# Hybrid decoder layer on eight cores: a fifteenth landing slot, another order of two PE steps, and residual rows turned on the core

## The edit

A fifteenth free slot is placed in SBUF (8 KB of each partition), and the scratch that the program sets aside for DMA is given as 2048 bytes. The first MLP unit lands in the new slot without a wait, and the waits of all others move on by one unit. PE turns the core's own rows after the values' block 2, and not ahead of it; scores and later blocks keep their order otherwise, with a block between each. The rows of x that the core owns are no longer loaded a second time: POOL copies them from the columns into `x_kept` (eight copies of 128 x 64), PE turns them after the weighted values, and ACT takes them out of PSUM into `xo`. The table of biases is loaded for 64 partitions, and copied from there to the other 64 by a DMA. ACT, and not SyncE, issues the first two LRU blocks.

```diff
 MASKED = -1e30
+ACT_BLOCKS = 2
 GAIN_ROWS = 16
...
-FREE_SLOTS, U_SLOTS = 14, 2
+FREE_SLOTS, U_SLOTS = 15, 2
 HI0, LO0 = FREE_SLOTS, FREE_SLOTS + U_SLOTS
...
 FRONT_SLOTS = (0, 2, 4, 6, 8, 9, 10, 11, 12, 13, 0, 2, 4, 5)
-MLP_SLOTS = (6, 7, 8, 9, 10, 11, 12, 1, HI0, LO0, 13, 3, HI0 + 1, LO0 + 1, 0, 2, 4, 5)
+MLP_SLOTS = (14, 6, 7, 8, 9, 10, 11, 12, 1, HI0, LO0, 13, 3, HI0 + 1, LO0 + 1, 0, 2, 4, 5)
 HI_SLOTS = {UNIT_XL: 1, UNIT_XL + 1: 3, UNIT_K: 5, UNIT_K + 1: 7, UNIT_V: 1, UNIT_V + 1: 3}
...
-def layer_kernel(nc, x_cols, x_own, lru_blocks, w_stream, params_in, gate_w_in, final_g,
+def layer_kernel(nc, x_cols, lru_blocks, w_stream, params_in, gate_w_in, final_g,
                  eye, bias_table, rope_table, out):
...
         row_scale = sb("row_scale", [P, SEQ])
+        x_kept = sb("x_kept", [P, KB, OWN])
...
         ROW_SUMS, OWN_SPREAD, SCALE_SPREAD = 4, 4, 5
-        OWN_TURN, SCORE_BANKS, WEIGHTED, SUM_BANKS = 4, (6, 7), 4, (5, 6)
+        OWN_TURN, SCORE_BANKS, WEIGHTED, SUM_BANKS, X_TURN = 4, (6, 7), 4, (5, 6), 7
         LRU_OUT, ATT_OUT, H_TURN, HALF_SUM, DOWN, UP_BANKS, UP_TURN = 0, 3, (7, 6), 3, 0, (1, 2), (4, 6)
...
         last_half_in = sem("last_half_in")
-        final_gain_in, gain_rows_in, xo_in = sem("final_gain_in"), sem("gain_rows_in"), sem("xo_in")
-        eye_in, params_sem, rope_in, bias_in, gate_w_sem = (
-            sem("eye_in"), sem("params_sem"), sem("rope_in"), sem("bias_in"), sem("gate_w_sem"))
+        final_gain_in, gain_rows_in = sem("final_gain_in"), sem("gain_rows_in")
+        x_copied, x_turned, xo_ready = sem("x_copied"), sem("x_turned"), sem("xo_ready")
+        eye_in, params_sem, rope_in, bias_rows_in, bias_in, gate_w_sem = (
+            sem("eye_in"), sem("params_sem"), sem("rope_in"), sem("bias_rows_in"), sem("bias_in"), sem("gate_w_sem"))
         out_stored = sem("out_stored")
...
                     sp.wait_ge(mlp_used, k - ring + 1)
-                elif k < 2:
+                elif 1 <= k < 3:
                     sp.wait_ge(k_summed, KEY_TILES)
-                elif k < 5:
-                    sp.wait_ge(qg_used, k - 1)
-                elif k == 5:
+                elif 3 <= k < 6:
+                    sp.wait_ge(qg_used, k - 2)
+                elif k == 6:
                     sp.wait_ge(own_summed, 1)
-                elif k < 10:
+                elif 7 <= k < 11:
                     sp.wait_ge(v_half, 1)
-                elif k < 14:
+                elif 11 <= k < 15:
                     sp.wait_ge(v_summed, KEY_TILES)
-                else:
-                    sp.wait_ge(out_used, k - 13)
+                elif k >= 15:
+                    sp.wait_ge(out_used, k - 14)
                 if n < UNITS - 1:
...
                 load_columns(kb)
-                load_lru_block(kb)
+                if kb >= ACT_BLOCKS:
+                    load_lru_block(kb)
             sp.dma_start(ident, eye).then_inc(eye_in, 16)
...
             sp.dma_start(gate_w[:, :, :, :], gate_w_in).then_inc(gate_w_sem, 16)
-            sp.dma_start(bias8[:, :], bias_table).then_inc(bias_in, 16)
+            sp.dma_start(bias8[0:OWN, :], bias_table).then_inc(bias_rows_in, 16)
             sp.dma_start(rope[:, :, :], rope_table).then_inc(rope_in, 16)
...
             load(UNIT_V + 1)
+            sp.wait_ge(bias_rows_in, 16)
+            sp.dma_start(bias8[OWN:P, :], bias8[0:OWN, :]).then_inc(bias_in, 16)
             sp.wait_ge(xl_summed, CB)
...
             load(UNIT_OUT + 3)
-            for k in range(10):
+            for k in range(11):
                 load_mlp(k)
             sp.wait_ge(prob_turned, PAIRS)
-            sp.dma_start(xo[:, :], x_own).then_inc(xo_in, 16)
             for hf in range(2):
...
                   .then_inc(gain_rows_in, 16)
-            for k in range(10, UNITS - UNIT_MLP):
+            for k in range(11, UNITS - UNIT_MLP):
                 load_mlp(k)
...
                 pool.wait_ge(x_in[kb], 16)
+                pool.tensor_copy(x_kept[:, kb, :], xt[:, kb, SEQ - OWN:SEQ]).then_inc(x_copied, 1)
                 pool.tensor_scalar(u_own[:, kb, :], xt[:, kb, SEQ - OWN:SEQ], params[:, PAR_N1_G + kb:PAR_N1_G + kb + 1], None, ALU.mult)\
...
                     last.then_inc(pv_done, 1)
+            def turn_x():
+                pe.wait_ge(x_copied, KB)
+                pe.wait_ge(prob_t_ready, PAIRS)
+                for i in range(CB):
+                    for hf in range(2):
+                        last = pe.matmul(bank(X_TURN)[half_of(hf), i * P:(i + 1) * P], x_kept[:, hf * CB + i, :], ident, start=True, stop=True)
+                last.then_inc(x_turned, 1)
...
             turn_keys(2)
+            values_of(range(2, 3))
             turn_own()
-            values_of(range(2, 3))
+            values_of(range(3, 4))
             scores(0)
-            values_of(range(3, 4))
+            values_of(range(4, 5))
             scores(2)
-            values_of(range(4, 6))
+            values_of(range(5, 6))
             turn_probs(0)
...
                 weighted_values(p)
+            turn_x()
             branch_sum(0, y_sq_done, lru_summed)
...
+            for kb in range(ACT_BLOCKS):
+                slot, cols = raw_slot(UNIT_XL), slice(kb * COLS, (kb + 1) * COLS)
+                act.dma_start(raw[slot][:, cols], lru_blocks[kb]).then_inc(xl_in[kb], 16)
             act.wait_ge(params_sem, 16)
...
                .then_inc(att_sq_done, 1)
+            act.wait_ge(x_turned, 1)
+            act.activation(xo[:, :], bank(X_TURN), ACT.Copy).then_inc(xo_ready, 1)
...
             dve.wait_ge(lru_rstd, 1)
-            dve.wait_ge(xo_in, 16)
+            dve.wait_ge(xo_ready, 1)
             dve.scalar_tensor_tensor(h_part[:, :], bank(LRU_OUT), rstd[:, LRU:LRU + 1], xo[:, :], ALU.mult, ALU.add).then_inc(h_part_ready, 1)
...
     own = np.concatenate([owned(core), owned(core)])
-    back = own[:, None] - keys[None, :]
+    back = owned(core)[:, None] - keys[None, :]
     count = sum(((back >= 0) & (back <= w) & (back % d == 0)).astype(np.float64) for w, d in ((128, 1), (512, 4), (2048, 16)))
...
     starts = (natural.reshape(TILES, P)[:, 0:2] != 0).astype(np.float32).reshape(1, -1)
-    bias = np.concatenate([bias, np.broadcast_to(starts, (P, 2 * TILES))], axis=1)
+    bias = np.concatenate([bias, np.broadcast_to(starts, (OWN, 2 * TILES))], axis=1)
     return columns, np.ascontiguousarray(bias), np.ascontiguousarray(rope)
...
         x_rows[at >= 0] = x[at[at >= 0]]
-        own = owned(core)
-        in_maps.append({"x_cols": np.ascontiguousarray(x_rows.T).reshape(KB, P, SEQ), "x_own": np.concatenate([x[own][:, :COLS], x[own][:, COLS:]], axis=0), **shared,
+        in_maps.append({"x_cols": np.ascontiguousarray(x_rows.T).reshape(KB, P, SEQ), **shared,
                         "bias_table": bias, "rope_table": rope})
-    nc = bacc.Bacc("TRN2", target_bir_lowering=False, num_devices=CORES)
+    nc = bacc.Bacc("TRN2", target_bir_lowering=False, num_devices=CORES, dynamic_dma_scratch_size=2048)
     in_maps = [{f"{n}_dram": v for n, v in m.items()} for m in in_maps]
```

## The computation

```python
u = rms_norm(h, norm1_g)
z = u @ w_in                                  # 1024 x 2560
q, k, v, xl, gl = split(z, 5)                 # 512 columns each
q, k = partial_rope(q), partial_rope(k)       # 8 heads of 64
attn = dilated_attention(q, k, v)             # causal, windows (128,1) (512,4) (2048,16)
lru = gelu(gl) * rg_lru(conv4(xl), gates, lambda)
mixed = concat([rms_norm(attn, attn_out_g), rms_norm(lru, lru_out_g)])
h = h + mixed @ w_out                         # 1024 x 1024
u = rms_norm(h, norm2_g)
f = square(relu(u @ w_mlp_up))                # 1024 x 4096
h = h + f @ w_mlp_down                        # 4096 x 1024
return rms_norm(h, final_g)
```

## Baseline

| | |
|---|---|
| time, median of 3 runs | 170.71 us (170.0 to 170.96) |
| the profiled execution: time; span of its slowest core | 171.33 us; 169.3 us |
| spans of the 8 cores | 166.0 to 169.3 us |
| mean granted TensorE clock of the cores | 0.979 to 0.992 |
| busy: PE, DVE, ACT, POOL | 154.9, 67.6, 68.1, 26.6 us |
| DMA: moved, mean rate | 51.86 MB, 306 GB/s |
| share of 16 DMA engines taken by the main queue | 92.2% |

### One profiled run, no edit

One profiled execution on the slowest core, in us unless ns is written; L12 is line 12 of the kernel. 1 busy time (PEld: TensorE's weight loads), 2 busy tenths in 40 slices (PEclk: granted clock), 3 DMA queues, 4 the chain that ended last, 5 costly groups with the idle time before them and its releaser, 6 DMA issues.

```text
span 169.3 us, 2017 instructions; the slowest of 8 cores (166.0 to 169.3 us)
## 1 busy us (share of the span) xinstructions
PE 154.9 (91%) x764; PEld 85.2 (50%) x764; DVE 67.6 (40%) x132; ACT 68.1 (40%) x107; POOL 26.6 (16%) x45
## 2 busy tenths in 40 slices
PE   7999999999999997899999899997699997999760
PEld 7988886865883264657854323332133222333110
DVE  1889937497379977689702500000000000000010
ACT  4598744419949999495350100210002001110011
POOL 1347502000100999200001101000000000000001
PEclk9999999999999999599999999999999999999997
DMA  3899999999999999988999999999999999999802
GB/s 88 258 318 333 328 321 328 358 343 346 337 283 319 337 327 317 354 292 271 275 306 317 319 354 343 348 332 336 379 310 346 350 337 358 337 348 338 262 35 62
DMA packets 10072, 51.86 MB, mean 306 GB/s; under 512 B 1360, under 2 KB 1744, under 8 KB 4560
## 3 DMA queue, kind: packets, MB, share of 16 engines
q1 hardware_dynamic: 9792, 51.42, 92.2%
q10 hardware_dynamic: 272, 0.33, 0.6%
HBM read 51.28 MB, written 0.26 MB: 304 GB/s over the span
## 4 chain that ended last, share of the span: by engine, by line
PE 41%; issue 38%; POOL 8%; ACT 7%; DVE 3%; POOLq 0%; ACTq 0%
PE ps L373 6%; PE ps L439 4%; PE ps L442 4%; PE ps L445 4%; PE ps L625 4%; PE ps L385 4%; PE ps L388 4%; PE ps L391 3%; POOL rope_tmp L335 2%; POOL rope_tmp L334 2%; ACT gate_i L743 2%; DVE hidden L971 1%; POOL rope_tmp L333 1%; POOL k_rows L336 1%; ACT decay_a L749 1%
## 5 line engine op out<-in xcount | busy, mean ns | idle before, releaser
L373 PE MATMUL ps<-raw,f 128*64 128x512 f32 x64 | 29.2, 597 | 2.5 <-DMA raw<-w_stream_dram 2.3
L373 PE MATMUL ps<-raw,u 128*64 128x512 f32 x64 | 29.0, 597 | 2.5 <-issue 1.5
L374 PE MATMUL ps<-raw,f 128*64 128x512 f32 x64 | 29.2, 598 | 0.0
L374 PE MATMUL ps<-raw,u 128*64 128x512 f32 x64 | 29.1, 597 | 0.0
L1103 DVE TENSOR_TENSOR y_out<-ps,final_gain 128x512 f32<-128x512 f32 x1 | 0.7, 692 | 62.0 <-ACT squares L846 62.0
L373 PEld LDWEIGHTS ps<-raw,f 128*64 128x64 f32 x64 | 8.1, 136 | 22.1 <-issue 13.4
L373 PEld LDWEIGHTS ps<-raw,u 128*64 128x64 f32 x64 | 8.3, 136 | 19.4 <-issue 16.6
L308 POOL TENSOR_TENSOR rstd<-mean_sq,minus_half 128x1 f32<-128x1 f32 x4 | 2.2, 552 | 94.3 <-DVE mean_sq L1005 94.3
L837 ACT ACTIVATE f<-ps 128x512 f32<-128x512 f32 x4 | 2.4, 598 | 31.8 <-PE ps L581 31.8
L385 PE MATMUL ps<-split,u_hi 128*128 128x512 f32 x48 | 15.2, 426 | 0.0
L388 PE MATMUL ps<-split,u_hi 128*128 128x512 f32 x48 | 14.2, 405 | 0.0
(11 more groups left out here) (141 smaller groups left out, 254.0 us busy)
## 6 DMA issues: line engine op xcount, KB each, us to landing
raw<-w_stream_dram SPq DMA_DIRECT2D x43, 1024.0 KB, 20.2
xt<-x_cols_dram SPq DMA_DIRECT2D x8, 256.0 KB, 7.1
raw<-lru_blocks_dram SPq DMA_DIRECT2D x8, 256.0 KB, 7.2
raw<-w_stream_dram SPq DMA_DIRECT2D x2, 512.0 KB, 31.0
gate_w<-gate_w_dram SPq DMA_DIRECT2D x1, 256.0 KB, 14.0
xo<-x_own_dram SPq DMA_DIRECT2D x1, 256.0 KB, 9.1
bias<-bias_table_dram SPq DMA_DIRECT2D x1, 196.0 KB, 13.9
final_gain<-final_gain ACTq DMA_DIRECT2D x6, 32.0 KB, 6.7
```

The lines of the kernel that those rows point to most:

```text
L373: pe.matmul(dst[0:OWN, :], act, weights[:, first_col:first_col + COLS], start=first, stop=last)
L374: return pe.matmul(dst[OWN:P, :], act, weights[:, first_col + COLS:first_col + 2 * COLS], start=first, stop=last)
```

## Timing with the edit

The kernel now needs 1.2% less time.

The changed kernel takes 0.988 of the time of the kernel before (95% interval 0.984 to 0.9919), which is about 168.8 us beside 170.87 us (ten executions of the kernel before, 170.0 to 171.34). The undisturbed executions lie between 168.17 and 169.64 us; in six of ten, two cores had a granted clock of 0.83 and the time was 187.8 us, and the comparison leaves those out. The profiled execution took 169.4 us, with spans of 163.8 to 167.5 us over the cores.

A forecast was written before the change was run, and what follows sets the result against it. The prediction took the kernel to be bound by its stream of weights at 344 GB/s. Gains of 1.8 (dry time), 0.8 and 0.1 (bytes) and 0.3 (earlier start) sum to 3.0 us: 170.7 becomes 167.7 us, range 165.8 to 170.2.

The forecast's parts named there:

- The stream sets the end: Whole kernel: the end is the weight bytes divided by 344 GB/s, plus every moment the DMA queue ran dry.
- The dry time is worth 1.8 us: In 74:78 and 82:86: DMA shares of 0.65 and 0.90 cost 1.8 us, which fifteenth slot and moved block win back.
- The moved block fills PE's wait of 2.0 us: Ahead of turning the own rows: fills PE's wait for POOL, so values that free four slots come about 2 us sooner.
- The bytes are worth 0.9 us: In the DMA stream: dropping xo (256 KB) saves 0.8 us, and the bias rows no longer from HBM perhaps 0.1 us.
- The earlier start is worth 0.3 us: At the start of the stream: two blocks issued by ACT start it about 0.3 us sooner.
- The turn of the residual rows reaches nothing: On PE ahead of the MLP: costs under 1 us, absorbed by PE's idle time, so nothing reaches the end.
- POOL's copies hold up DVE: Front work: 8.4 us more on POOL delays DVE's weight splitting, PE 4 us later, 172 us; slower by over 0.5%: 0.08.

## Afterwards

### Why the prediction was right or wrong

The forecast was 167.7 us (165.8 to 170.2) from 170.7 us, as 1.8 us for dry time, 0.9 us for bytes and 0.3 us for the earlier start. The changed kernel takes 0.988 of the time before, about 168.8 us: faster, in the range, and with two thirds of the gain of 3.0 us. That the sum came this close is in part luck: of the largest term, 1.8 us, hardly anything was measured, and the step priced at 0.3 us gave 0.7 us together with the moved block.

**The main cause of the gain is a stream that is shorter and, less surely, one that starts sooner; that it is no longer interrupted gave little.** Over cores with a granted clock of 0.975 or more, the kernel before takes 167.5 to 167.6 us, with the saved bytes alone 166.8 us, with everything but the fifteenth slot 166.1 us, with everything 165.6 to 165.8 us, and with the fifteenth slot alone 167.7 us. The standard errors are 0.1 to 0.2 us. That the bytes give 0.7 us is shown by a run of their own. The next 0.7 us are shown for two steps together, the two blocks issued by ACT and the moved block, not for either.

**The stream sets the end: right.** PE's idle time in the MLP, most of it waits for landings, shrank with the stream from 4.2 to 1.9 us, and the MLP ended 2.2 us sooner although it started 1.0 us later. It was not so where PE was slower. On a chip whose cores mostly had 0.91 to 0.97 of the clock, three close versions of the change (the moved block put back; the residual rows loaded again; the probabilities turned a block later) had no wait for a landing in the MLP and were level with the kernel before (0.9988 to 1.0025). On another, where two cores ran at 0.83, the changed kernel took 187.95 us beside 185.58 us by its slowest core, and no run shows why.

**The dry time is worth 1.8 us: wrong, and the step that failed.** I took the missing share of the sixteen DMA engines (0.35 of 4 us and 0.10 of 4 us) for time by which the end would move. With the fifteenth slot alone the share rose from 0.65 to 1.00, and the kernel took 167.7 us beside 167.6 us; on top of the rest the slot gave 0.2 to 0.5 us, not clear of the errors. The dry time itself was won and then lost. Of the sixteen increments that end one load, the last is the one that PE waits for. Over the seven loads across the dry stretch (from unit 5 of the MLP to unit 12) the last increments took 24.5 us before and 22.7 us with the slot alone, 1.8 us less. Over the next eighteen they took 55.4 us before and 57.4 us with the slot alone, so that the last whole unit landed 0.6 us later than before. In the whole change the lead of the last increments fell from 3.0 us to 2.0 us on the same way. The first and the last of the sixteen were 1.5 us apart behind the dry stretch, and 5.1 us apart at the end with the slot alone. Why the last parts of the loads fall back when the stream was not interrupted stays open. By the Trainium skill's page "DMA: Bandwidth & Descriptors", section "Why a DMA increments its semaphore by 16 and not by 1", a load runs on up to 16 engines "that finish independently", and only the full 16 means that all data landed. The increments in these traces agree: 1.5 to 5.1 us lie, as means over cores, between the first and the sixteenth.

The 1.8 us were also read from one core. In the kernel before, the share in 74:78 was 0.56 to 0.78 on the five cores whose granted clock had fallen (0.72 in 68:74), and 0.87 to 0.98 on the three that kept 1.00. With the saved bytes alone, 14 slots and the old order, no core of full clock fell in the traced execution, and the share was 0.91 to 1.00 on them. So the dry stretch came with the lower clock. The likely link is that a slower PE frees the slots later; no run changed the clock by itself.

**The moved block fills PE's wait of 2.0 us: wrong.** PE now waits 2.0 us for the probabilities, on all eight cores. The own rows are turned at 68.6 us, where they were turned at 68.1 us before (means of eight cores), so the scores and the softmax that follow from them come no sooner, and PE reaches the next link a block earlier and stands there. With the old order and the rest of the change the cores took 165.7 us, with the whole change 165.6 us. Such a wait can have a cost of its own, at either place. Behind it the granted clock fell to the lower level of 1.2 GHz on five of eight cores in the kernel before (0 to 3 and 5), and on two (2 and 7) in the changed kernel. The timeline of the changed kernel, core 2 and then core 4 (start us, us):

```profile
79.57 1.07 PE L532 MATMUL ps<-consts,prob 128*128 128x128 f32 x6 [2.04 <-DVE prob L1011]
80.40 1.26 PE L391 MATMUL ps<-split,u_hi 128*128 128x512 f32 x3
81.45 1.49 PE L394 MATMUL ps<-split,u_hi 128*128 128x512 f32 x3
82.73 1.49 PE L397 MATMUL ps<-split,u_lo 128*128 128x512 f32 x3
```

```profile
79.41 1.07 PE L532 MATMUL ps<-consts,prob 128*128 128x128 f32 x6 [2.02 <-DVE prob L1011]
80.24 0.94 PE L391 MATMUL ps<-split,u_hi 128*128 128x512 f32 x3
81.01 0.85 PE L394 MATMUL ps<-split,u_hi 128*128 128x512 f32 x3
81.70 0.86 PE L397 MATMUL ps<-split,u_lo 128*128 128x512 f32 x3
```

A group of three such matmuls takes 1.49 us on core 2 and 0.86 us on core 4. Core 2's MLP starts at 99.7 us and core 4's at 98.0 us, and core 2 is the core that sets the time (167.5 us beside 163.8 us).

That fewer cores fell could itself be a part of the gain, and no run sets it apart. It is not all of it: in the two traced executions the cores that fell took 168.3 us before and 167.1 us after, and those that did not 166.9 us and 165.1 us.

**The bytes are worth 0.9 us: right, 0.7 us measured** (standard error 0.25), and that is with the turn of the residual rows paid for. **The earlier start is worth 0.3 us: in kind borne out, in size open.** With ACT issuing two blocks the first increment of the first weights came 0.5 to 0.6 us sooner than without. Together with the moved block this gave 0.7 us at 14 slots. The moved block gave 0.1 us when it was added last, with 15 slots; what it gives with 14 slots was not run.

**The turn of the residual rows reaches nothing: not shown by itself.** It took 0.88 us on PE's path ahead of the MLP, which started 1.0 us later, and where the stream set the end the bytes still gave 0.7 us with it. On the chip where PE never waited for a landing in the MLP those 0.88 us should count, but the version without the turn, which loads 256 KB more, was no faster there (1.0025 of the kernel before, interval 0.998 to 1.0071).

**POOL's copies hold up DVE: did not come.** The eight copies took 4.1 us of POOL on core 2, half of the 8.4 us allowed for; DVE was busy for 68.0 us beside 67.6 us, and the own rows were turned 0.5 us later, not 4 us.

### What to carry to other kernels

A DMA share below 1.00 in a stretch is not yet time that can be won at the end. Here it was filled, the last increments behind it came 1.4 us sooner, and at the end nothing was left. So follow the last increment of the loads from the stretch to the end, and look at all cores: the stretch may be dry only where the clock fell. Fewer bytes had a forecast that held, 0.7 of 0.9 us. A block moved ahead of a wait helps only if the next link does not wait on the same chain; here the same 2.0 us turned up there.

### What the hardware showed that I had not expected

- The sixteen parts of a load drift apart in a stream that never pauses, as means over cores: 2.3 us for the first weights, 3.0 us at MLP unit 3, 4.4 us at unit 17, 5.1 us at unit 30 with the slot alone.
- The last increments of eighteen loads took 55.4 us in the kernel before and in the change with 14 slots, whose streams had run dry ahead of them, and 56.4 to 57.4 us in the four other versions.
- One and the same 2.0 us pause of PE was followed by the 1.2 GHz level on five of eight cores in one execution of the kernel before, and on two of eight in one of the changed kernel.
- The kernel before took 170.9 us on one chip and 173.5 us on another, where the mean granted clock was 0.93 to 0.96. The change gained 1.2% on the first, and three versions close to it gained nothing clear on the second.
